# Router stage of a two-layer prompt-and-sample model: Sqrt for the norms, transposes for the token rows, the shift added at eviction

**Trace summary.** How to read it: one execution, slowest core, us unless ns; L and a number is a source line. 1 busy time by engine, 2 the same in 40 slices (tenths; PEclk the granted TensorE clock), 3 DMA queues, 4 the chain that set the end, 5 groups by cost and what they waited for, 6 DMA issues and landing times.

```text
span 1218.2 us, 13198 instructions
## 1 busy us (share of the span) xinstructions
PE 1112.2 (91%) x5608; PEld 633.1 (52%) x5608; DVE 395.8 (32%) x967; ACT 171.1 (14%) x317; POOL 20.9 (2%) x43
## 2 busy tenths in 40 slices
PE   4889999987799889999999978999989999999996
PEld 2556654843446455455555535776564555454453
DVE  0331143065213221222222256467311222222236
ACT  2200000023111310000000012162211000000011
POOL 0000000013000000000000000000000000000000
PEclk9989999869899679999999999999859999999998
DMA  9726777259915129999999760335306999999921
GB/s 381 310 89 234 291 288 275 86 172 421 361 66 207 69 88 412 395 381 380 381 380 380 321 265 12 131 139 220 130 1 279 411 396 382 380 381 380 382 117 44
DMA packets 43142, 317.27 MB, mean 260 GB/s; under 512 B 3171, under 2 KB 8051, under 8 KB 11587
## 3 DMA queue, kind: packets, MB, share of 16 engines
q1 hardware_dynamic: 33504, 297.80, 60.2%
q0 software_dynamic: 2896, 10.77, 2.3%
q10 hardware_dynamic: 6674, 7.75, 1.9%
HBM read 311.18 MB, written 5.13 MB: 260 GB/s over the span
## 4 chain that ended last, share of the span: by engine, by line
PE 85%; DVE 6%; DMA 4%; ACT 3%; issue 1%; ACTq 0%; DVEq 0%
PE banks L701 21%; PE banks L1279 18%; PE banks L1318 9%; PE banks L1257 8%; PE banks L1365 7%; PE banks L784 3%; DMA ring<-in_w 3%; PE banks L1229 2%; PE banks L710 2%; PE banks L815 1%; DMA hT<-in_xT 1%; PE banks L1227 1%; PE banks L1293 1%; PE banks L884 1%; PE banks L1341 1%
## 5 line engine op out<-in xcount | busy, mean ns | idle before, releaser
L701 PE MATMUL banks<-uT,ring 128*128 128x320 f32 x448 | 129.4, 450 | 11.7 <-DVE scr L1854 4.8
L1279 PE MATMUL banks<-ring,scr 128*64 128x512 f32 x512 | 114.4, 600 | 4.4 <-issue 4.4
L701 PEld LDWEIGHTS banks<-uT,ring 128*128 128x128 f32 x448 | 88.1, 198 | 53.4 <-issue 12.5
L1318 PE MATMUL banks<-ring,scr 128*64 128x512 f32 x512 | 113.4, 595 | 0.0
L1279 PE MATMUL banks<-scr 128*64 128x512 f32 x512 | 112.6, 592 | 0.0
L1257 PE MATMUL banks<-scr 128*128 128x128 f32 (+1 forms) x864 | 108.0, 284 | 2.5 <-DVE scr L1647 2.5
L1257 PEld LDWEIGHTS banks<-scr 128*128 128x128 f32 x864 | 104.2, 200 | 4.3 <-DVE scr L1647 2.7
L1365 PE MATMUL banks<-scr 128*128 128x320 f32 (+1 forms) x288 | 82.9, 443 | 14.0 <-ACT scr L509 11.6
L1279 PEld LDWEIGHTS banks<-ring,scr 128*64 128x64 f32 x512 | 38.0, 138 | 77.0 <-issue 77.0
L1279 PEld LDWEIGHTS banks<-scr 128*64 128x64 f32 x512 | 37.7, 137 | 72.1 <-issue 72.1
L1365 PEld LDWEIGHTS banks<-scr 128*128 128x128 f32 (+1 forms) x288 | 53.3, 192 | 37.5 <-issue 14.6
(11 more groups left out here) (336 smaller groups left out, 1070.3 us busy)
## 6 DMA issues: line engine op xcount, KB each, us to landing
ring<-in_ew SPq DMA_DIRECT2D x68, 2048.0 KB, 10.1
ring<-in_w SPq DMA_DIRECT2D x40, 2048.0 KB, 9.5
scr<-in_ew SPq DMA_DIRECT2D x34, 2048.0 KB, 14.4
scr<-in_v POOLq DMA_DIRECT2D x16, 256.0 KB, 15.2
scr<-in_kT POOLq DMA_DIRECT2D x13, 256.0 KB, 9.1
out_hgrn<-scr ACTq DMA_DIRECT2D x4, 576.0 KB, 6.1
scr<-in_s POOLq DMA_DIRECT2D x1, 2048.0 KB, 10.4
hT<-in_xT ACTq DMA_DIRECT2D x1, 1280.0 KB, 15.8
```

The source lines that it names most:

```text
L701: last = mm(out, a, b, start=(first and i == 0), stop=(final and i == len(pairs) - 1))
L1279: ins = mm(ps[bank][SLOTS * x:SLOTS * x + SLOTS, :], xe[:, kk, SLOTS * x:SLOTS * x + SLOTS], wab[SLOT[n]][:, x, kk % 4, :], start=(kk == 0 ...
L1318: ins = mm(ps[5 + c][SLOTS * x:SLOTS * x + SLOTS, :], actT[:, f, SLOTS * x:SLOTS * x + SLOTS], wab2[SLOT[n]][:, x, f % 2, 512 * c:512 * c ...
```

**Starting point.**

| what | us |
|---|---|
| median of 3 runs | 1221.58 (1217.04 to 1222.69) |
| the profiled execution, its own time | 1219.87 |
| span of its profile | 1218.2 |
| PE busy | 1112.2 (91%) |
| DVE busy | 395.8 (32%) |
| ACT busy | 171.1 (14%) |
| one VectorE operation out of PSUM, 128x512 (L1675) | 0.688 |
| four transposes of 128x128 (L1305, at 710.11) | 0.64 |
| position products of the router (L701, from 901.40) | 3.84 |
| Ln of the turned square sums, 128x3 (L455); reciprocal of 128x3 (L1591) | 0.26; 0.18 |
| one expert job in the middle of a layer (965.41 to 998.13) | 32.7 |
| TensorE's granted clock from 399 to 426 us, of full speed | 0.56 |
| bytes moved in the first 25.5 us | 9.8 MB |

**Reference program.**

```python
def _rmsnorm(x, w):
    y = xf * lax.rsqrt(jnp.mean(xf * xf, axis=-1, keepdims=True) + NORM_EPS)
    return y * w

for l in range(DEPTH):
    mods = (c @ ada_w[l] + ada_b[l]).reshape(b_sz, 1, 6, D_MODEL)
    ...
    u = _rmsnorm(h, norm_mix[l]) * (1.0 + scale1) + shift1
    out = mixer(u)                      # attention and HGRN, or RG-LRU
    h = h + gate1 * out
    u = _rmsnorm(h, norm_ffn[l]) * (1.0 + scale2) + shift2
    h = h + gate2 * _hier_moe(u, ...)
y = _rmsnorm(h, norm_final)

def _hier_moe(u, rg_w, rg_b, re_w, re_b, w1, w3, w2):
    g_prob = softmax(t @ rg_w + rg_b); g_val, g_idx = top_k(g_prob, 1)
    e_logits = (t @ re_w + re_b) of the chosen group
    e_val, e_idx = top_k(softmax(e_logits), 2)
    weights = g_val * e_val / sum(e_val)
    act = silu(t @ w1[e]) * (t @ w3[e])
    y = sum over chosen e of weights * (act @ w2[e])
```

**Modification.** ScalarE takes one Sqrt where it took Ln and then Exp, and VectorE the reciprocal. `tokens` on TensorE becomes four transposes, and VectorE evicts: it multiplies by `rcol` and adds the shift, which `shift_tokens` has spread over token rows beforehand. Two of the six evictions stand ahead of the wait for `rexp_out`, four behind `sel_ready`. `lr_product` stays between the groups of the output projection. The input loads change their queue and order. The bias products move into the attention units.

```diff
@@ -202,6 +201,7 @@
         const = sb("const", P, N_CONST)
         cols = sb("cols", P, N_COLS)
         ones = sb("ones", P, P)
+        eps = sb("eps", P, 1)
         cT = sb("cT", P, DT, CW)
         mods = sb("mods", P, 2, 48, NSEQ)
         gain = sb("gain", P, 4, DT, NSEQ)
...
@@ -365,19 +364,21 @@
                     load(at + 6 * NPAIR + i, I["ew"][l, bass.ds(most, 1), 2 * i:2 * i + 2, :, :]
                          .rearrange("o h p n -> p (o h) n"), halves)
 
+            sp.dma_start(hT[:, :, :], I["xT"]).then_inc(sem("xT_in"), 16)
             for n in range(AT_MOE[0]):
                 load(n, I["w"][n, :, :])
             sp.wait_ge(sem("past_in3"), 128)
             experts(0, (("res0_ps", 1), ("kv_stored", 64)))
             for n in range(AT_ODD, AT_MOE[1]):
                 load(n, I["w"][n - MOE_PIECES, :, :])
-            experts(1, (("odd_mix_ready", 2), ("ends_stored", 32)))
+            experts(1, (("odd_mix_ready", 2), ("ends_stored", 32), ("bias_ev", 10)))
 
...
@@ -412,14 +413,21 @@
 
         @block.scalar
         def _(e):
-            for name, dst in (("cT", cT[:, :, :]), ("xT", hT[:, :, :]), ("const", const[:, :]), ("cols", cols[:, :]),
-                              ("rw", rw[:, :, :, :]), ("rb", rb[:, :, :])):
-                e.dma_start(dst, I[name]).then_inc(sem("router_in" if name in ("rw", "rb") else f"{name}_in"), 16)
+            e.dma_start(cT[:, :, :], I["cT"]).then_inc(sem("cT_in"), 16)
+            e.dma_start(const[:, 0:K_COS], I["const"][:, 0:K_COS]).then_inc(sem("const_in"), 16)
+            e.dma_start(cols[:, :], I["cols"]).then_inc(sem("cols_in"), 16)
+
+            def later_inputs():
+
+                e.dma_start(const[:, K_COS:N_CONST], I["const"][:, K_COS:N_CONST]).then_inc(sem("router_in"), 16)
+                e.dma_start(rw[:, :, :, :], I["rw"]).then_inc(sem("router_in"), 16)
+                e.dma_start(rb[:, :, :], I["rb"]).then_inc(sem("router_in"), 16)
+
 
             def squares(n):
 
                 if n >= 1:
-                    e.activation(stat[:, 56:57], const[:, K_EPS:K_EPS + 1], ACT.Ln)
+                    e.activation(stat[:, 56:57], eps[:, :], ACT.Sqrt)
                 for m in range(DT):
                     if n == 0 and m == 0:
                         e.wait_ge(sem("xT_in"), 16)
...
@@ -433,30 +441,20 @@
 
                 squares(n)
                 if n == 0:
-                    e.wait_ge(sem("const_in"), 16)
+                    e.wait_ge(sem("ones_ready"), 2)
                 e.wait_ge(sem("sumsq_ready"), n // 2 + 1)
-                e.activation(rstd[:, :], ps[7][:, 0:T], ACT.Ln, bias=const[:, K_EPS:K_EPS + 1], scale=1.0 / D)\
+                e.activation(rms, ps[7][:, 0:T], ACT.Sqrt, bias=eps[:, :], scale=1.0 / D)\
                     .then_inc(sem("rms_ready"), 1)
-                e.wait_ge(sem("rms_ready"), (1, 2, 4)[n // 2])
-                if n == 2:
-                    e.activation(rms, rstd[:, :], ACT.Exp, scale=0.5).then_inc(sem("rms_ready"), 1)
-                e.activation(rstd[:, :], rstd[:, :], ACT.Exp, scale=-0.5).then_inc(sem("rstd_ready"), 1)
 
             def norm_ffn(l):
 
                 squares(2 * l + 1)
-                eps = const[:, K_EPS:K_EPS + 1]
                 e.wait_ge(sem("lr_ps"), 2 * l + 1)
                 e.copy(lr[0:64, 0:T], ps[5][0:64, 0:T]).then_inc(sem("lr_ev"), 1)
-                e.activation(rrow[32:64, :], ps[5][32:64, 0:T], ACT.Ln, bias=eps[32:64, :], scale=1.0 / D).then_inc(sem("lr_ev"), 1)
-                e.wait_ge(sem("lr_ev"), 5 * l + 2)
-                e.activation(rrow[32:64, :], rrow[32:64, :], ACT.Exp, scale=0.5).then_inc(sem("lr_ev"), 1)
                 e.wait_ge(sem("lr_ps"), 2 * l + 2)
-                e.activation(rcol, ps[4][:, 0:192].rearrange("p (t n) -> p t n", t=TT)[:, :, 32], ACT.Ln, bias=eps, scale=1.0 / D)\
-                    .then_inc(sem("lr_ev"), 1)
-                e.wait_ge(sem("lr_ev"), 5 * l + 4)
-                e.activation(rcol, rcol, ACT.Exp, scale=-0.5).then_inc(sem("lr_ev"), 1)
-                e.wait_ge(sem("lr_ev"), 5 * l + 5)
+                e.activation(stat[:, 52:55], ps[4][:, 0:192].rearrange("p (t n) -> p t n", t=TT)[:, :, 32], ACT.Sqrt,
+                             bias=eps[:, :], scale=1.0 / D).then_inc(sem("lr_ev"), 1)
+                e.activation(stat[:, 57:58], eps[:, :], ACT.Exp)
 
             def shift_prompt():
 
...
@@ -510,13 +512,7 @@
                         .then_inc(sem(f"xe_ev{l}"), 1)
 
             def experts(l):
-                for n in range(6):
-                    t, d0 = n // 2, 512 * (n % 2)
-                    if n == 4:
-                        weights(l, 0)
-                    e.wait_ge(sem("utok_ps"), 6 * l + n + 1)
-                    e.activation(utok[0:TROWS[t], t, d0:d0 + 512], ps[n % 4][0:TROWS[t], :], ACT.Copy,
-                                 scale=rcol[0:TROWS[t], t:t + 1]).then_inc(sem("utok_ev"), 1)
+                weights(l, 0)
                 weights(l, 1)
                 gathered(l, 0)
                 e.wait_ge(sem("over_ready"), l + 1)
...
@@ -591,6 +588,13 @@
                     e.wait_ge(sem("supd_ev"), 2 * h + 2)
                     e.dma_start(O["hgrn"][:, :, h, :], S_END[:, :, h, :]).then_inc(sem("hgrn_stored"), 16)
 
+            def shifts_out(l, i):
+
+                x, rows = i // 2, P if i < 2 else NS_TOK
+                e.wait_ge(sem("bias_ps"), 3 + 4 * l + i)
+                e.copy(shifts[0:rows, x, 512 * (i % 2):512 * (i % 2) + 512],
+                       ps[(3, 4, 3, 4)[i] if l == 0 else 4 + i][0:rows, :]).then_inc(sem("bias_ev"), 1)
+
             def spread_out(s):
 
                 e.wait_ge(sem("spv_used"), s + 1)
...
@@ -730,12 +733,9 @@
                                  u_of=u_of if n == 0 else None)
                     last.then_inc(sem(f"{name}_ps"), 1)
                     if l is not None:
-                        for j in ((1, 2), (3,), (4,), (5,))[m]:
+                        for j in ((0, 1, 2), (3,), (4,), (5,))[m]:
                             lr_product(l, j)
                 used(at)
-                if l is not None:
-                    lr_product(l, DT - 2)
-                    lr_product(l, DT - 1)
 
             def main_bank(n):
 
...
@@ -1080,10 +1083,23 @@
                 mm(ps[7][0:NS_TOK, 64:104], const[seqs, K_OH:K_OH + NS_TOK], sb9[seqs, :, :].rearrange("p l n -> p (l n)"),
                    start=True, stop=True).then_inc(sem("bias_ps"), 1)
 
-            def shift_rows(l, half, bank):
-
-                for i in range(4):
-                    last = mm(ps[bank][seqs, P * i:P * i + P], shift(2 * l + 1)[:, 4 * half + i, :], ident, start=True, stop=True)
+            def shift_tokens(l, i):
+
+                n = 4 * l + i
+                bank, x, half = ps[(3, 4, 3, 4)[i] if l == 0 else 4 + i], i // 2, i % 2
+                if l == 0 and i == 1:
+                    pe.wait_ge(sem("spv_row"), 4)
+                elif l == 0 and i >= 2:
+                    pe.wait_ge(sem("bias_ev"), n + 1)
+                if i == 2:
+                    pe.wait_ge(sem("srep_ready"), l + 1)
+                for j in range(4):
+                    m = 4 * half + j
+                    if x == 0:
+                        o, tok = bank[:, P * j:P * j + P], shift(2 * l + 1)[:, m, 0:1].broadcast_to([P, P])
+                    else:
+                        o, tok = bank[0:NS_TOK, P * j:P * j + P], srep[l][:, m, :]
+                    last = mm(o, tok, ident, start=True, stop=True)
                 last.then_inc(sem("bias_ps"), 1)
 
...
@@ -1111,32 +1127,34 @@
                 elif n == UNITS + 1:
                     out_first(2)
                     out_first(3)
+                if n == HG + 1:
                     biases()
+                elif n == HG + 3:
+                    biases_out()
                 if 1 <= n < UNITS + 1:
                     turn_weights(n - 1)
                 if 2 <= n < UNITS + 2:
                     values(n - 2)
-                if n == UNITS + 1:
-                    shift_rows(0, 0, 3)
                 if n >= HEADS + 3:
                     turn_out(n - HEADS - 3)
-            biases_out()
-            pe.wait_ge(sem("bias_ev"), 2)
-            shift_rows(0, 1, 3)
+                if n == UNITS + 1:
+                    shift_tokens(0, 0)
+                elif n == UNITS + 2:
+                    shift_tokens(0, 1)
 
             def lr_product(l, m):
 
                 if m == 0:
                     pe.wait_ge(sem("lru_ev" if l else "spv_ev"), 16 if l else 4)
                 pe.wait_ge(sem("sq_ready"), DT * (2 * l + 1) + m + 1)
-                pe.wait_ge(sem("g_ready"), 9 * l + m + 1)
+                pe.wait_ge(sem("g_ready"), DT * l + m + 1)
                 mm(ps[5][0:RW, 0:T], rw[:, l, m, :], uT[:, m, :], start=(m == 0), stop=(m == DT - 1))
                 ins = mm(ps[5][RW:2 * RW, 0:T], ones[:, 0:RW], sq[:, m, :], start=(m == 0), stop=(m == DT - 1))
```

(49 more changed lines are left out.)

**Outcome.** New time over old: 0.9632, so faster.

The changed kernel takes 1174.87 us, the median of four runs (1168.18 to 1180.18), against 1219.31 for the kernel before beside it. The ratio is 0.9632, 95% interval 0.9563 to 0.9702: 44 us faster. The profiled execution took 1179.46 us with a span of 1177.7; before it was 1219.87 and 1218.2, so the two traces differ by 40.5 us.

A forecast was written before the change was run, and what follows sets the result against it. The prediction took TensorE's turning of six token tiles to bound the first router stage while VectorE waited. Its sum was 1221.6 - 19 - 18 - 4 - 3 + 2, about 1179 us, range 1171 to 1189.

The forecast's parts named there:

- TensorE's time in the router stage: Router stages: TensorE's turning of six token tiles ends the chain; transposes hide it, saving 19 us in the first, 18 second.
- the earlier start by Sqrt: First router stage: Sqrt and a reciprocal start the logits near 400.5 us instead of 404.8.
- the two evictions in VectorE's chain: First router stage: two evictions of 0.69 us each are inserted into VectorE's chain at about 405.4 us.
- The other four evictions: First router stage: four evictions, 2.8 us, fit behind the 3.8 us of position products.
- The start: Input loads: xT first, other inputs waiting, squares ahead of the ada products, which end near 28 us: 4 us less.
- the fourth weight piece: Start of the kernel: by the bytes moved, this piece for the ada products lands near 26 us, an estimate.
- The norms: Before the odd projection and after the last norm: Exp table load and Exp leave the path, 3 us together.
- the same less a reciprocal: After the last norm: Exp table load of 1.28 us and Exp of 0.48 leave the path, less a reciprocal.
- The 2 us for a slower gather: Gather: 2 us taken back for work at the lower clock after a longer idle TensorE.
- the slower outcome: Both layers' first expert jobs at TensorE's lower clock: 21 us lost, about 1243 us; chance of slower 0.02.

**Why the prediction held, and which of its steps did not.**

**The main cause is TensorE's time in the router stage, and the prediction had it.** Before, TensorE spent 23 us in each stage on making token rows, with a one-row product and four identity products for each of six tiles. The position products that the expert picks need stood behind them in its program, while VectorE idled for 16 us. The change makes the rows by transposes and lets VectorE add the shift while it evicts. The prediction gave 19 us to the first stage and 18 to the second. The traces show 19.4 and 18.75, that is 38.1 of the 40.5 us by which they differ. Transposes alone, put into the kernel before (without the shift of the token rows), gave 29.4 us, and in that trace the two stages are 31.2 us shorter. The other 6.9 us of the 38.1 are left for the rest of the change. Once TensorE waits for the selection, the earlier start by Sqrt counts, and less the two evictions in VectorE's chain it is 3.0 us in the first stage. The old products alone, put back into the changed kernel, cost 29 us by the medians and 24.4 us in the two stages. They cost less there than they did before: the first tile begins 0.8 us behind ScalarE's copy of the sums, and in the kernel before, where it waits for ScalarE's roots, 2.9 us. With ScalarE's two Exps moved ahead in the kernel before, the selection came 15 us earlier and the time fell by only 4.7 us, because TensorE still ran its six tiles first. Position products ahead of the tiles, with the tiles as dear as before, were not tried. The gather needs the token rows too, and their last product ends at 425.1 us in the trace before, so that could bring the gather, at 433.59, forward by 8.5 us at most.

**The earlier start by Sqrt came as it was priced.** The prediction began the logits 4.3 us earlier and then charged VectorE 1.4 us for two evictions in the chain. The trace shows the logits 1.5 us after ScalarE's copy of the sums instead of 5.9, so 4.4 us earlier, and the pair of evictions at 1.41 us. The other four evictions took 2.65 us, beside 3.84 us of position products, so they cost nothing, as predicted.

**The start is the step that failed: 4 us were forecast and half a microsecond came.** The inputs did arrive as forecast: the squares began at 6.95 us instead of 17.15, and the fourth weight piece let the last of the ada products (they make the shifts and scales of the norms) begin at 26.74, where the prediction put its landing near 26. But the prediction gave the ada products the pace of the unbroken row before, 7.07 us for four batches. TensorE had now to wait 2.99 and 2.45 us for the last two pieces, its granted clock fell, and the last batch took 3.56 us. So the products ended at 30.30 us and not near 28, against 32.07 before. The projection began 1.76 us earlier (34.30 for 36.06), and its first 64 products took 20.46 us instead of 19.17. The granted clock in these stretches, in the windows of the changed kernel and then of the kernel before (the columns are the stretch and its length, busy us of PE, PEld, DVE, ACT and POOL with counts, granted clock, DMA share, GB/s):

```profile
15.00:22.00 7.00, 3.67 (x36) 0.76 (x32) 4.77 (x5) 1.70 (x2) 0.00 (x0) 1.00 1.03 438
22.00:26.70 4.70, 2.29 (x16) 0.33 (x16) 0.53 (x1) 0.00 (x0) 0.00 (x0) 0.63 0.97 415
26.70:30.30 3.60, 3.56 (x16) 0.59 (x16) 0.00 (x0) 0.00 (x0) 0.00 (x0) 0.53 1.02 437
30.30:40.00 9.70, 6.33 (x15) 4.19 (x16) 3.39 (x9) 5.64 (x9) 0.00 (x0) 0.66 1.02 432
```

```profile
25.00:32.10 7.10, 7.08 (x65) 1.98 (x64) 2.64 (x4) 3.56 (x4) 0.00 (x0) 1.00 1.01 384
32.10:40.00 7.90, 4.56 (x13) 3.03 (x14) 3.90 (x10) 4.25 (x8) 0.00 (x0) 0.81 1.01 431
```

ScalarE's eviction ahead of VectorE's chain then began at 54.78 us instead of 55.26.

A second term was missing there: the reciprocal of the first norm, 2.15 us for 128x320, which the forecast put at nothing. With the loads of before put back alone, VectorE took that reciprocal at 29.84 us and was not through with the product behind it until 34.84. The projection then began at 37.37 and the eviction at 56.56, which is 1.3 us later than in the kernel before. With xT early, both are done by 22.53. So the early loads were worth 1.8 us at this point, and 1.3 of them made up for what the changed kernel loses without them. The kernel with the old loads took 1176.04 us, which its runs cannot tell from 1174.87.

What was won at the start is not seen further on. ScalarE's copy of the sums in the first router stage began at 399.75 us, 0.8 us later than the 398.95 of the kernel before. Kernels with the same program up to there differ by more: the kernel before and the two made from it by an edit in the router stage show 398.95, 398.23 and 401.62, and the changed kernel and the one with the old products put back 399.75 and 393.73. In each of these traces TensorE waits for weight pieces between 282 and 315 us. Whether a gain at the start reaches the end of the kernel is not shown.

**The norms gave about half of their 3 us.** Before the odd projection the Exp's table load and the Exp left the path: from the start of ScalarE's root to VectorE's first shift it is 0.56 us instead of 2.34, the 1.8 us of the prediction. After the last norm the prediction expected the same less a reciprocal, which by its sum of 3 us had about half a microsecond. The reciprocal of 128x320 took 2.15 us, so the path from ScalarE to the first output grew by 0.4 us, from 2.41 to 2.81. The Trainium skill, "VectorE: DVE Perf Modes", the section on the fixed hardware budget, says that reciprocal is an iterative divide with a repeat count of 8. The trace agrees in kind: 2.15 us against 0.49 us for a VectorE addition of the same 128x320.

**The 2 us for a slower gather were not needed.** The prediction had taken them back for gather work at the lower clock. The first 48 gather products took 7.61 and 8.53 us in the two layers, and 8.56 and 7.68 before. From the gather to the next squares, the expert stages took 295.8 and 294.6 us, where they had taken 294.9 and 296.0. So the slower outcome that was named beside the forecast, 1243 us by a lower clock through the first expert job of both layers, did not come: in the first layer the granted clock is 0.89 from 415 to 449 us, the gather and most of the first job, and 1.00 from there to 690 us; in the second it is 0.91 from 867 to 901 us and 1.00 from there to 1141.

**The sum, and the luck in it.** The forecast of 1179 us (its terms add up to 1179.6) lies 4 us above the median of 1174.87, and its 42 us of gain beside 40.5 us between the two traces and 44 between the medians. Against the traces its misses have both signs. Up to the first router stage 4 us were forecast and 0.8 lost, and the norms gave 1.6 us less than forecast. The router stages gave 1.1 us more, and the expert stages 0.5 us instead of a loss of 2. Another 1.2 us came between the norm before the odd projection and the second router stage, which no term named and no run explains. So the two router stages were foreseen, and that the rest came out even is luck. The runs of the changed kernel spread over 12 us, so the 4 us between forecast and median are within what single runs differ by.

**What to carry to other kernels.**

When one engine idles in a stage, look at the program order of the engine that releases it: work that nobody needs yet can stand ahead of the work that is waited for, and moving the waiter's own inputs ahead was then worth 4.7 us here, of 44. Turn tiles by transposes, and add a row's bias at eviction rather than by a product. A load that arrives early is only worth the time at which the consumer's last piece lands, and a consumer that waits for pieces may run them at a lower clock, as TensorE did here at 0.53 instead of 1.00. Price a reciprocal by its size: it took 0.18 us for 128x3 and 2.15 us for 128x320.

**What the runs showed of the hardware.**

TensorE can be busy without a break and keep its lower clock. In the kernel before, the token products ran back to back for 16 us at a granted clock of 0.50, that is 1.2 GHz; ahead of them TensorE had been idle from 399.8 to 401.8 us. In the changed kernel with these products put back TensorE was busy for 3.48 of the 4.5 us ahead of them, at 1.00, and the clock still fell to 0.50 during the first tile and stayed there through 13 us of unbroken work. The windows of the kernel before, then of the changed kernel with the products:

```profile
399.00:401.80 2.80, 0.40 (x3) 0.26 (x3) 0.29 (x2) 2.73 (x5) 0.00 (x0) 1.00 0.87 336
...
408.00:424.00 16.00, 16.00 (x44) 8.77 (x43) 1.44 (x9) 2.84 (x5) 0.00 (x0) 0.50 0.00 0
```

```profile
390.00:394.50 4.50, 3.48 (x20) 1.38 (x18) 2.33 (x6) 0.89 (x2) 0.00 (x0) 1.00 0.24 42
394.50:397.00 2.50, 2.50 (x13) 1.49 (x11) 1.69 (x12) 1.77 (x4) 0.00 (x0) 0.86 0.95 400
397.00:410.00 13.00, 13.00 (x33) 7.08 (x32) 7.55 (x37) 0.40 (x2) 0.00 (x0) 0.50 0.17 71
```

So part of what these products cost was their clock: in that kernel the one-row product took 1.12 us in the first tile and 2.07 us in the next ones. Which of the two kinds of product lets the clock fall was not tried.

The Trainium skill, "TensorE: Matmul & The Clock Gate", section Terms, calls the transpose mode four times faster for float32. Here four transposes took 0.49 us at a granted clock of 1.00 (16 in 1.97 us), and four products of the same size with the identity took 1.02 us at 1.00 (the shift rows between the output projection's groups, 369.65 us). The measured factor at the same clock is 2.1. At a granted clock of 0.50 it is much the same: 0.96 us (8 in 1.92 us at 406.88 us) against 1.97 us for a tile of the same size in the kernel before (423.14 us). Only between products at 1.2 GHz and transposes at 2.4 GHz was it 4.
